# Slots of 96 per expert: twelve passes of column pieces instead of sixteen whole passes in a mixture-of-experts kernel

### Which function is being tuned?

```python
def moe_ffn(h, router_w, router_bias, w1, w3, w2):
    scores = jax.nn.softmax(tok @ router_w, axis=-1)
    sel = scores + router_bias
    ...
    _, eidx = lax.top_k(jnp.where(emask, sel, -jnp.inf), TOP_K)
    a = jnp.einsum('md,edf->mef', tok, w1)
    b = jnp.einsum('md,edf->mef', tok, w3)
    g = jax.nn.silu(a) * b * combine[..., None]
    return jnp.einsum('mef,efd->md', g, w2) 
```

### What was edited?

Each expert gets 96 slots, numbered in one row: expert `e` has slots `96e` to `96e + 95`, and 16 x 96 = 1536 slots are 12 passes of 128. A pass holds slots of two experts, so its matmuls are cut into pieces of the stationary columns, each with its own expert's weights: pass 0 has three pieces of 32 columns of expert 0 and one of expert 1, pass 1 has 64 of expert 1 and 64 of expert 2, pass 2 has one piece of 32 of expert 2 and three of expert 3, and so on by threes (`pieces`). A piece writes its own rows of the PSUM bank and streams all 512 moving columns. The transposes stay whole, but take every second column (`turn_x`, `turn_g`), because the layout of the weights changes too: a partition now holds two neighbouring rows of w1, w3 or w2, so that runs in memory are 2 KB and 8 KB. Weights of `up` and `down` get semaphores of their own; `up`'s slot is loaded again when the expert's last `up` is done, and no longer after its `down`. Ranks above 96 go to further passes of 128 whole slots, which come in pairs that overlap: two gathers, two `up`, then two `down`. The loops over passes are written out; only the pairs are a loop.

```diff
-MAX_EXTRA = 8
+CAP = 96
+NP = CAP * NE // P
+MAX_EXTRA = 10
...
+        base, base_cap = (self.base[:, i] for i in range(2))
+        for j in range(2):
+            L(tt(self.tmp[:], self.oh[:, j], tokens("first_slot", NE), ALU.mult))
+            L(dve.tensor_reduce(self.base[:, 0, j * NT:(j + 1) * NT], self.tmp[:], AX, ALU.add))
+        L(dve.tensor_scalar(base_cap, base, float(CAP), None, ALU.add))
...
+        over, within = (self.over[:, i] for i in range(2))
+        dve.tensor_scalar(over, rank, CAP - 0.5, None, ALU.is_gt)
+        L(tt(slot, rank, base, ALU.add))
+        dve.tensor_scalar(within, over, -1.0, 1.0, ALU.mult, ALU.add)
+        L(tt(base_cap, base_cap, over, ALU.mult))
+        L(tt(slot, slot, base_cap, ALU.subtract))
+        starts = cst(k, "pass_start").unsqueeze(2).to_broadcast([P, NP - 1, 2 * NT])
+        L(tt(self.beyond[:, 1:NP], slot.unsqueeze(1).to_broadcast([P, NP - 1, 2 * NT]), starts, ALU.is_gt))
+        tt(self.part[:], self.beyond[:, 0:NP], self.beyond[:, 1:NP + 1], ALU.subtract)
+        L(tt(self.tv[:].rearrange("p (j t) -> p j t", j=2), tv, within.rearrange("p (j t) -> p j t", j=2), ALU.mult))
+        val = self.val[:].rearrange("p j t e -> p (j t) e")
+        L(tt(val, val, over.unsqueeze(2).to_broadcast([P, 2 * NT, NE]), ALU.mult))
+        parts = self.part[:].rearrange("p r n -> p n r")
+        tt(self.valr[:, :, 0:NP], parts, self.tv[:].unsqueeze(2).to_broadcast([P, 2 * NT, NP]), ALU.mult)
+        L(tt(self.valr[:, :, NP:].rearrange("p n (r e) -> p n r e", e=NE), val.unsqueeze(2).to_broadcast([P, 2 * NT, 4, NE]),
+             parts[:, :, 0:4].unsqueeze(3).to_broadcast([P, 2 * NT, 4, NE]), ALU.mult))
+        L(dve.tensor_reduce(over, self.beyond[:, 1:NP].rearrange("p r n -> p n r"), AX, ALU.add))
+        L(dve.scalar_tensor_tensor(out=slot, in0=over, scalar=float(-P), in1=slot, op0=ALU.mult, op1=ALU.add))
...
+def up_weights(k, slot):
+
+    w = (k.w13a if slot < 2 else k.w13b)[:, slot % 2]
+    return w.rearrange("p k c -> p (k c)").rearrange("p (w k f) -> p w k f", w=2, f=DE)
+
+
+def down_weights(k, slot):
+    return (k.w2a if slot < 2 else k.w2b)[:, slot % 2]
+
+
+def load_up(k, sp, l, slot, e, done):
+
+    for w, name in enumerate(("moe_w1", "moe_w3")):
+        src = k.A[name][l, e].rearrange("o (b p c) f -> p (o b) (c f)", p=P, c=2)
+        dst = up_weights(k, slot)[:, w].rearrange("p (b c) f -> p b (c f)", c=2)
+        sp.dma_start(dst, src).then_inc(done, 16)
+
+
+def load_down(k, sp, l, slot, e, done):
+
+    src = k.A["moe_w2"][l, e].rearrange("o (p c) n -> p (o c) n", c=2)
+    sp.dma_start(down_weights(k, slot), src).then_inc(done, 16)
...
-            last = dve.tensor_scalar(ex[:, 0, (r - 1) * NE:r * NE], k.counts[:], float(P * r), None, ALU.is_gt)
+            last = dve.tensor_scalar(ex[:, 0, (r - 1) * NE:r * NE], k.counts[:], float(CAP + P * (r - 1)), None, ALU.is_gt)
...
+    first_pass = lambda e: CAP * e // P
+    last_pass = lambda e: (CAP * e + CAP - 1) // P
+    uses = lambda i: 16 * (i // NW + 1)
+    puts = lambda slot: 16 * (NP // NW)
+    ending = lambda i: [e for e in range(NE) if last_pass(e) == i]
+    starting = lambda i: [e for e in range(NE) if first_pass(e) == i]
+
+    def pieces(i):
+
+        a = P * i
+        while a < P * i + P:
+            e, o = a // CAP, a % P
+            n = min(CAP * (e + 1) - a, 64 if i % 3 == 1 else 32)
+            yield e, o, n
+            a += n
...
+        first_experts(k, sp, l, k.n_ahead[l], NW)
+        for i in range(NP):
+            for e in ending(i):
+                if e + NW < NE:
+                    sp.wait_ge(h_done, i + 1)
+                    load_up(k, sp, l, e % NW, slice(e + NW, e + NW + 1), w_up[e % NW])
+            for e in ending(i - 1):
+                if e + NW < NE:
+                    sp.wait_ge(y_done, i)
+                    load_down(k, sp, l, e % NW, slice(e + NW, e + NW + 1), w_down[e % NW])
...
+                sp.wait_ge(h_done, 2 * j + (NP + c - 1))
+                load_up(k, sp, l, c, expert[c], w_up[c])
+            for c in range(2):
+                sp.wait_ge(y_done, 2 * j + (NP + c - 1))
+                load_down(k, sp, l, c, expert[c], w_down[c])
...
+                x = XG[:, slot].rearrange("p (b q c) -> p b c q", b=KT // 2, c=2)[:, kk // 2, kk % 2]
+                last = pe.transpose(bank(k, kk // 4)[:, (kk % 4) * P:(kk % 4 + 1) * P], x, ident)
...
+        def up_rows(kk, slot, b, rows):
+            out = bank(k, 2 + b)[rows].rearrange("p (w f) -> p w f", w=2)
+            return pe.matmul(out, XT[:, kk, rows], w13(slot)[:, :, kk], start=kk == 0, stop=kk == KT - 1)
...
+                g = G[:].rearrange("p (q c) -> p c q", c=2)[:, f]
...
+        def down_rows(hh, f, slot, rows):
+            return pe.matmul(bank(k, 5 + hh)[rows], GT[:, f, rows], w2(slot)[:, f, 512 * hh:512 * hh + 512],
+                             start=f == 0, stop=f == 1)
+
+        def down(i):
+            for e in starting(i):
+                pe.wait_ge(w_down[e % NW], 16 * (e // NW + 1))
             for hh in range(2):
                 for f in range(2):
-                    last = pe.matmul(bank(k, 5 + hh), GT[:, f], w2(slot)[:, f, 512 * hh:512 * hh + 512],
-                                     start=f == 0, stop=f == 1)
+                    for e, o, n in pieces(i):
...
+        pe.wait_ge(got[0], 16)
+        turn_x(0).then_inc(x_turned, 1)
+        for i in range(NP):
             pe.wait_ge(x_kept, 2 * (i + 1))
-            pe.wait_ge(w_in[c % 4], 48 * (q + c // 4 + 1))
-            if not isinstance(i, int) or i >= 2:
+            for e in starting(i):
+                pe.wait_ge(w_up[e % NW], 32 * (e // NW + 1))
+            if i >= 2:
                 pe.wait_ge(g_ready, i - 1)
-            up(c % 4, c % 2).then_inc(h_done, 1)
-            if c < NE - 1:
-                pe.wait_ge(got[(c + 1) % NW], 16 * (q + (c + 1) // NW + 1))
-                turn_x((c + 1) % NW).then_inc(x_turned, 1)
-            if not isinstance(i, int) or i >= 1:
+            for kk in range(KT):
+                for e, o, n in pieces(i):
+                    last = up_rows(kk, e % NW, i % 2, slice(o, o + n))
+            last.then_inc(h_done, 1)
+            if i + 1 < NP:
+                pe.wait_ge(got[(i + 1) % NW], uses(i + 1))
+                turn_x((i + 1) % NW).then_inc(x_turned, 1)
...
+            i = 2 * j + NP
+            for c in range(2):
+                pe.wait_ge(got[c], 16 * j + uses(NP + c))
+                pe.wait_ge(x_kept, 2 * (i + c))
+                turn_x(c).then_inc(x_turned, 1)
+                pe.wait_ge(x_kept, 2 * (i + c) + 2)
+                pe.wait_ge(w_up[c], 32 * j + 32 * (NE // NW + 1))
+                pe.wait_ge(g_ready, i + (c - 1))
+                for kk in range(KT):
+                    last = up_rows(kk, c, c, slice(0, P))
+                last.then_inc(h_done, 1)
+            for c in range(2):
+                pe.wait_ge(g_ready, i + (c + 1))
+                pe.wait_ge(gT_kept, i + c)
+                turn_g().then_inc(g_turned, 1)
+                pe.wait_ge(gT_kept, i + (c + 1))
+                pe.wait_ge(y_kept, 2 * (i + c))
+                pe.wait_ge(w_down[c], 16 * j + 16 * (NE // NW + 1))
+                for hh in range(2):
+                    for f in range(2):
+                        last = down_rows(hh, f, c, slice(0, P))
+                last.then_inc(y_done, 1)
+        further_pairs(pe, body)
```

More of the change, by code:

```diff
@@ L1497, in turn_g @@
-            return last
-        def down(slot):
+                g = G[:].rearrange("p (q c) -> p c q", c=2)[:, f]
+                last = pe.transpose(bank(k, 4)[:, f * P:(f + 1) * P], g, ident)
+            return last
+        def down_rows(hh, f, slot, rows):
[4 more added lines that the diff above has]
+                pe.wait_ge(w_down[e % NW], 16 * (e // NW + 1))
@@ L1520, in step @@
                     pe.wait_ge(y_kept, 2 * (i - 1))
-                down((c - 1) % 4).then_inc(y_done, 1)
+                down(i - 1).then_inc(y_done, 1)
             pe.wait_ge(g_ready, i + 1)
             turn_g().then_inc(g_turned, 1)
-        pe.wait_ge(got[0], 16)
-        turn_x(0).then_inc(x_turned, 1)
-        for c in range(3):
-            step(0, c)
-        with pe.Fori(0, 3) as q:
-            for c in range(3, 7):
-                step(q, c)
-        step(0, NE - 1)
-        pe.wait_ge(gT_kept, NE)
@@ L1534, in _ @@
[L1534 to L1547 removed]
+        pe.wait_ge(gT_kept, NP)
@@ L1599, in _ @@
-        extra_passes(act, body)
+            if i >= 1:
+                keep_last_y(i)
+        keep_last_y(NP)
+        def body(j):
+            i = 2 * j + NP
+            for c in range(2):
+                act.wait_ge(x_turned, i + (c + 1))
+                keep_x().then_inc(x_kept, 1)
+                act.wait_ge(h_done, i + (c + 1))
+                act.wait_ge(g_ready, i + c)
+                silu(c).then_inc(silu_done, 1)
+            for c in range(2):
+                act.wait_ge(y_done, i + (c + 1))
```

(2 more changed lines are left out.)

293 lines of the change are left out of this document (115 added, 178 removed).

### What did one profiled run look like?

How to read it: one execution, slowest core, us unless ns; L and a number is a source line. 1 busy time by engine, 2 the same in 40 slices (tenths; PEclk the granted TensorE clock), 3 DMA queues, 4 the chain that set the end, 5 groups by cost and what they waited for, 6 DMA issues and landing times. The chain is left out here.

```text
span 1213.4 us, 11347 instructions
## 1 busy us (share of the span) xinstructions
PE 982.0 (81%) x3860; PEld 571.5 (47%) x3860; DVE 480.6 (40%) x1010; ACT 195.3 (16%) x452; POOL 291.4 (24%) x372
## 2 busy tenths in 40 slices
PE   6999999999998287885499999926944699999800
PEld 5644566667776133315244444405834344444400
DVE  0033333443214687676612112129296421121147
ACT  2100112222204300011011111122011011111121
POOL 0033023302220223252211221104271112212114
PEclk8999999999999657995599999975665699999955
DMA  6323568556810644454398998449540169898241
GB/s 250 128 78 125 190 226 302 202 187 239 293 48 19 209 179 138 144 176 143 99 310 311 337 316 313 151 143 313 193 157 19 35 232 325 315 333 299 92 174 72
DMA packets 123878, 237.10 MB, mean 195 GB/s; under 512 B 13335, under 2 KB 84559, under 8 KB 123174
## 3 DMA queue, kind: packets, MB, share of 16 engines
q1 hardware_dynamic: 111830, 214.46, 51.0%
q0 software_dynamic: 12000, 22.03, 5.0%
HBM read 226.79 MB, written 67.69 MB: 243 GB/s over the span
## 5 line engine op out<-in xcount | busy, mean ns | idle before, releaser
L333 PE MATMUL banks<-expert_w_a,xT 128*128 128x512 f32 x576 | 257.5, 601 | 1.2 <-ACT glu_gate L475 1.2
L333 PEld LDWEIGHTS banks<-expert_w_a,xT 128*128 128x128 f32 x576 | 152.5, 270 | 88.1 <-issue 46.9
L1491 PE MATMUL banks<-expert_w_a,moe_rowsT 128*128 128x512 f32 x288 | 132.0, 613 | 4.2 <-DVE moe_rowsT L1604 4.2
L1491 PE MATMUL banks<-expert_w_b,moe_rowsT 128*128 128x512 f32 x256 | 112.5, 592 | 0.0
L1686 POOL DMA_INDIRECT results<-moe_results,moe_put_column x34 | 34.4, 1011 | 299.1 <-DVE moe_results L1613 282.4
L1607 DVE TENSOR_TENSOR moe_gated<-moe_silu,banks 128x256 f32<-128x256 f32 x34 | 14.3, 421 | 216.6 <-ACT moe_silu L1555 216.6
L517 DVE TENSOR_TENSOR qk_rows<-banks,b_in_chunk 128x512 f32<-128x512 f32 x24 | 16.6, 692 | 191.8 <-PE banks L333 125.0
L1491 PEld LDWEIGHTS banks<-expert_w_a,moe_rowsT 128*128 128x128 f32 x288 | 55.2, 197 | 69.2 <-issue 65.9
L1491 PEld LDWEIGHTS banks<-expert_w_b,moe_rowsT 128*128 128x128 f32 x256 | 47.4, 190 | 53.6 <-issue 53.6
L599 POOL TENSOR_TENSOR rope_parts<-qk_rows,constants 128x128 f32<-128x128 f32 x24 | 18.9, 790 | 196.9 <-DVE qk_rows L517 196.9
L1502 PE MATMUL banks<-expert_w_a,moe_gatedT 128*128 128x512 f32 x144 | 65.0, 594 | 1.0 <-DVE moe_gatedT L1610 1.0
(11 more groups left out here) (277 smaller groups left out, 1339.0 us busy)
## 6 DMA issues: line engine op xcount, KB each, us to landing
expert_w_a<-in_moe_w SPq DMA_DIRECT2D x54, 1024.0 KB, 10.4
expert_w_b<-in_moe_w SPq DMA_DIRECT2D x48, 1024.0 KB, 10.9
expert_w_a<-in_w_in SPq DMA_DIRECT2D x10, 2048.0 KB, 8.1
out_s_attn<-in_cache_attn_w SPq DMA_DIRECT2D x8, 2044.0 KB, 18.7
expert_w_a<-in_cache_attn_w SPq DMA_DIRECT2D x32, 256.0 KB
join_results<-results SPq DMA_DIRECT2D x16, 512.0 KB
q_broadcast<-sample_q SPq DMA_DIRECT2D x8, 512.0 KB
rows<-h SPq DMA_DIRECT2D x8, 512.0 KB
```

Of the source, the lines that this page charges most:

```text
L333: last = pe.matmul(bank(k, u % 2), tile_cols(kk, c // 3, t), W[:, (c + 1) % 2, kk], start=kk == 0, stop=kk == KT - 1)
L1491: last = pe.matmul(bank(k, 2 + b), XT[:, kk], w13(slot)[:, kk], start=kk == 0, stop=kk == KT - 1)
```

### What were the times without the change?

| | us |
|---|---|
| median of 3 runs | 1216.87 |
| lowest to highest | 1215.56 to 1220.15 |
| the profiled execution, time | 1215.34 |
| the profiled execution, span of the core | 1213.4 |
| PE busy | 982.0 (81%) |
| DVE busy | 480.6 (40%) |
| POOL busy | 291.4 (24%) |
| ACT busy | 195.3 (16%) |

### What was expected?

PE was taken to bound the two expert stages, with DMA close behind. Savings of 19.7 us in layer 0 and 23.2 in layer 1, less 4.7 of routing, make 38.2: 1177.1 profiled, 1179 as median, range 1166 to 1209.

### What happened to the run time?

New time over old: 0.9652, so faster.

The changed kernel takes 1175.28 us (median of 4 runs, 1170.59 to 1177.62), beside 1217.41 of the kernel before (4 runs): ratio 0.9652, 95% interval 0.9624 to 0.968. The prediction was 1179, range 1166 to 1209. It had forecast a saving of 38 us; 42 came by the medians, 39.3 by the two profiled executions. The profiled execution took 1176.02 us, its span is 1174.2 (before 1215.34 and 1213.4).

What follows compares the result with a forecast made beforehand.

Steps and rivals of the forecast that it cites:

- Pass: Expert stages on PE: a pass takes 12.2 us, start to start, in place of 11.39; twelve replace sixteen.
- The lift from 12.03 to 12.2: Pass time: 12.2 was taken between 12.03 (excess per burst) and 12.38 (excess per step).
- two readings of the excess: Column groups' extra time per pass: 0.64 us if paid once a burst; 0.67 plus 0.32 if by step.
- Rival 1: Grouped streams of 512 columns hinder one another: bursts 1.38 times as long, pass 15.6 us, 1258 us in all; 8%.
- Rival 2: Strided loads in turn_x and turn_g count in full: 1.2 us a pass, 1209 us in all; 12%.
- the note on 16-byte lines: Trainium skill, SBUF: two accesses to a line suffice for full bandwidth, so strided transpose loads would stay as they are.
- Weights: Expert weight supply: demand 402 GB/s against 370 assumed; 3 us of waiting in layer 0, none in layer 1.
- Rival 3: Expert weights come at 340 GB/s and PE waits for DMA: 17 us more, 1196 us; 12%.
- Pair: The two overlapping further passes after the twelve: 28 us a layer against 14.8 for the old single one.
- routing: DVE's added steps for first slots and behind the ranks, all bare: 2.3 us a layer, 4.7 in all.
- Stages: The two expert stages: 19.7 us saved in layer 0 and 23.2 in layer 1.
- the ends: Start and end of a layer's twelve passes: 3.5 us on top of 146.4, giving 149.9.

Runs made afterwards that it cites:

- four pieces everywhere: The changed kernel with all passes cut into four pieces of 32 columns, those of 64 + 64 too: 1171.79 us.
- transposes in groups: The changed kernel with turn_x and turn_g as products with the identity in column groups: 1188.56 us; with a quarter less weight traffic 1189.06.
- whole columns: The changed kernel with each of the twelve passes multiplying all 128 columns by one expert's weights: 1170.24 us; with a quarter less weight traffic 1160.12.
- one piece after the other: The changed kernel with up's two loops swapped, all sixteen products of one piece before those of the next: 1462.28 us.
- The old layout: The changed kernel with weights in runs of 1 KB and 4 KB and contiguous columns for all transposes, as before: 1187.28 us.
- further passes one after the other: The changed kernel with the two further passes of a pair run in sequence, weights still loaded ahead: 1180.98 us.

### Why was the prediction right?

- **Pass.** 12.2 was said, 12.18 measured. Its two parts were each a little low: four bursts at 0.16 gave 0.64, and the groups cost 0.70; the strided loads were taken at nothing and cost 0.09. The lift from 12.03 to 12.2, to lie between the bounds, made up for both; that was luck, as nothing in it stood for the strided loads. Of the two readings of the excess, once for each burst or for each step, the first is nearer (four pieces everywhere left the pass at 12.17). The cause is the change between whole and grouped columns, which only the transposes in groups showed. The parts don't add exactly: with contiguous transposes the grouped pass takes 11.97, so a strided burst right after a grouped one costs 0.21, not 0.09. What there makes the difference stays open.
- **Rival 1** (streams hinder one another) fell with the first `up`: 7.00, a ratio of 1.02 to whole columns. By the 3.07 and 2.38 of the Trainium skill ("TensorE: Matmul & The Clock Gate", Part 3) it would have been 1.3; the measurement decides, 4 x 16 records in the time of 16 to 2%. What could have made it true is the order of the loops, as one piece after the other showed.
- **Rival 2** (strided loads in full) was priced at 1.2 us a pass; 0.09 to 0.21 were measured. The two ends of that term were read from the wrong row: 190 ns are the loads of `up`, while the contiguous loads of the transposes took 146 in the same trace. So the loads did not stay as they are, as the prediction took from the note on 16-byte lines; they grew by 61 ns, to 207. And the step "in a transpose no long stream hides it" was wrong the other way: of the 61 ns all but 9 don't show in the length of a burst. Nothing was nearly the right size for the term, but not for the reason given.
- **Weights.** The place (pass 9, expert 13) and the absence in layer 1 were right. The amount is luck in part: 1.9 us came at pass 9, where 3 were booked, and 1.3 at pass 1, which I hadn't foreseen. Two terms behind it were off and offset each other. The supply was not 370 GB/s but 391 to 399 at a share of 1.03, and 385 on the mean from the first `up` to that of pass 9, as it starts slowly (117 and 247 GB/s in the first 4.6 us). And 385 x 111.83 us are 43.1 MB, not the 41.0 that I had counted ahead of pass 9; SP had issued later loads before that pass began, but which bytes make up the 2 MB I haven't traced.
- **Rival 3** (weights at 340) didn't come. The old layout shows how thin the forecast was: it has 366 to 373 GB/s, the very 370 that I had assumed, and PE waited 13.5 us there, not 3, and lost 5.1 more to the clock, which the prediction didn't price. Had the longer runs brought no more than 370, the kernel would have taken some 1191 us by these figures (an estimate: 1175.3, with 10.3 more of waits and 5.1 for the clock), where the prediction says 1179.
- **Pair** 27.8 for 28, **routing** 2.5 for 2.3 in layer 0 (from the copy of the logits to the table 18.68, before 16.21), 14 silu records a layer, and 0.2 us of idle time of PE that no event ended, so instructions didn't come late.
- **Stages.** 21.2 and 24.3 saved for 19.7 and 23.2. The twelve passes took 151.6 and 148.9 us for 152.9 and 149.9; the ends, booked at 3.5, were some 2.7 in layer 1. The first stage began 2.2 us later than routing explains, which is within the spread of the runs.

### What carries over to other kernels?

Column groups let pieces of different experts share a pass at no cost in the long streams, if neighbours in the instruction stream lie in different groups; they cost 0.13 to 0.22 us where the engine changes between whole and grouped columns. With fewer passes the demand for weights rises, and once it meets the supply further gains on PE buy waits, and after the longer waits a lower clock too: whole columns saved some 15 us of PE work and 5 us of time. Look next at what runs with nothing beside it: the pair was 15% of the stage, and merging it into one pass gave 24 us, for 0.8 of routing a layer.

### What did the runs show of the hardware?

- Four column groups with 512 moving columns run fully abreast, 64 records in 7.00 us (16 whole ones 6.87), beside DMA engines at a share of 1.03.
- The supply to one core reached 391 to 401 GB/s with runs of 2 KB and 8 KB, and 366 to 373 with 1 KB and 4 KB, the engines full in both. The Trainium skill ("DMA: Bandwidth & Descriptors", "Where 436 GB/s comes from") gives some 358 GB/s for one core, half of what a stack of HBM has for two. This program runs on one core, and it lay above that figure in both layouts.
- A strided load of stationary columns (8 bytes apart) took 207 ns in the mean and a contiguous one 146, in bursts of transposes that grew by 9 ns a load.
- Idle times of PE of 2.69 to 3.93 us for weights were followed by bursts of 8.5 to 8.8 us in place of 7.0 to 7.1 (after all five: 3.93, 3.27, 3.16, 2.98 and 2.69), the nine of 1.2 to 2.0 us by none. One idle time alone doesn't decide it: with the further passes one after the other, gaps of 0.96, 1.32 and 0.59 us within 11 us were followed by a `down` of 5.39 in layer 1, and 1.04, 1.02 and 0.59 in layer 0 by one of 3.70. Around the wait of 2.69 (712.3 to 715.0) the clock is still granted in full while PE idles and when it starts again. Then it falls to 0.50, the lower of its two levels (1.2 for 2.4 GHz), for some 3 us:

```profile
712.00:724.00 12.00, 9.31 (x69) 3.21 (x69) 1.00 (x2) 0.74 (x2) 2.46 (x4) 0.86 1.06 353
715.00:716.00 1.00, 1.00 (x12) 0.45 (x16) 0.00 (x0) 0.00 (x0) 0.48 (x1) 1.00 1.18 330
717.00:718.00 1.00, 1.00 (x9) 0.33 (x5) 0.00 (x0) 0.00 (x0) 0.00 (x0) 0.50 1.09 367
718.00:719.00 1.00, 1.00 (x12) 0.42 (x8) 0.00 (x0) 0.00 (x0) 0.00 (x0) 0.50 1.08 394
720.00:722.00 2.00, 2.00 (x24) 0.79 (x20) 0.00 (x0) 0.00 (x0) 0.00 (x0) 1.00 1.09 360
```

- The first `up` of a stage took 8.4 to 10.0 us in place of 7.0 to 7.1 wherever whole transposes stood ahead of it and the loops were in their order. In layer 0 of the changed kernel, where it took 9.41, the clock was granted at 0.50 until some 606 us, after PE had idled 8.76 us. Its length differs from run to run with unchanged code and is part of their spread.
